# A gating bias moves from TensorE to VectorE, and the order of the branch products changes, in a two-block transformer in float32

### What is the reference?

```python
def sgu_branch(zu, zv, ln_g, ln_b, w_s, bias):
    zu = gelu(zu)
    zv = layer_norm(gelu(zv), ln_g, ln_b)
    zv = zv.reshape(bsz, seq // CHUNK, CHUNK, SGU_HEADS, SGU_HEAD_DIM)   # chunks of 128, 8 heads of 128
    sv = einsum('hts,bnshd->bnthd', w_s, zv) + bias.T[None, None, :, :, None]
    return zu * sv.reshape(bsz, seq, SGU_WIDTH)

def s5_branch(xa, ...):            # 512 channels, 32 groups, 64 complex states, both directions
    y = d * u + s5_scan(forward) + s5_scan(backward)
    y = gelu(y)
    return y * sigmoid(y @ w_glu)

proj = n @ w_in                    # xa, zu, zv and the two gates
ya, yb = s5_branch(xa, ...), sgu_branch(zu, zv, ...)
merged = sigmoid(gate_a) * (ya @ w_proj_a) + sigmoid(gate_b) * (yb @ w_proj_b)
h = h + merged @ w_out
h = h + memory_cross_attention(rms_norm(h), memn, w_q, w_k, w_v, w_xo)
h = h + swiglu(rms_norm(h))
# then the second block: two layers of local attention, a dense FFN, and a mixture of 8 experts
```

### What does the change do?

The one-row bias products go; VectorE adds the bias, copied to all partitions by one 512 KB load that is issued before the zu units are evacuated, to each gating unit in PSUM and then multiplies. The y products come right behind the gating products. Three chunks of w_proj_b follow, then w_glu, then the fourth chunk of w_proj_b, then w_proj_a. The plans of chunks and of units, and VectorE's order, follow suit.

```diff
-    c += [("k8", "w_proj_b", i) for i in range(4)]
-    c += [("k4", "s5_w_glu", 0)] + [("k4", "w_proj_a", i) for i in range(2)]
+    c += [("k8", "w_proj_b", i) for i in range(3)]
+    c += [("k4", "s5_w_glu", 0), ("k8", "w_proj_b", 3)] + [("k4", "w_proj_a", i) for i in range(2)]
...
     add("sgu", 4)
-    add("pb", 4)
     add("y", 4)
+    add("pb", 3)
     add("glu", 2)
+    u.append(("pb", 3))
     add("pa", 4)
...
-        sbias = yaT.rearrange("p a t -> p (a t)")
+        sbias = big[:, 8192:9216].rearrange("p (n m) -> p n m", m=P)
...
             pe.wait_ge(loads["sgu"], 16)
-            pe.wait_ge(loads["sbias"], 16)
             pe.wait_ge(ones_ready, 1)
             for u in range(4):
                 open_unit(pe, ("sgu", u))
                 for j in range(2):
                     hd = 2 * u + j
                     for b in range(TB):
-                        o = bank(("sgu", u))[:, j * TOK + b * P:j * TOK + (b + 1) * P]
-                        nc.tensor.matmul(o, zv[:, b, hd * P:(hd + 1) * P], sguT[:, hd, :], start=True, stop=False)
-                        last = nc.tensor.matmul(o, ones[0:1, :], sbias[0:1, hd * P:(hd + 1) * P],
-                                                start=False, stop=True)
+                        last = nc.tensor.matmul(bank(("sgu", u))[:, j * TOK + b * P:j * TOK + (b + 1) * P],
+                                                zv[:, b, hd * P:(hd + 1) * P], sguT[:, hd, :], start=True, stop=True)
                 close_unit(last, ("sgu", u))
-            evacuated(pe, ("sgu", 3))
-            for i in range(4):
-                form_a(("pb", i), ("k8", "w_proj_b", i), zuT)
-
             pe.wait_ge(scan_done, 1)
             evacuated(pe, ("kmat", 0))
             for q in range(4):
...
                 close_unit(last, ("y", q))
+            evacuated(pe, ("sgu", 3))
+            for i in range(3):
+                form_a(("pb", i), ("k8", "w_proj_b", i), zuT)
+
             pe.wait_ge(yg_ready, 4)
             form_a4("glu", ("k4", "s5_w_glu", 0), ygT, 0)
+            form_a(("pb", 3), ("k8", "w_proj_b", 3), zuT)
             pe.wait_ge(ya_ready, 2)
...
             free_unit(last, ("kmat", 0))
+
+            act.dma_start(big[:, 8192:9216], a["sgu_bias"].to_broadcast([P, D])).then_inc(loads["sbias"], 16)
...
-            act.dma_start(sbias[0:1, :], a["sgu_bias"]).then_inc(loads["sbias"], 16)
...
+            dve.wait_ge(loads["sbias"], 16)
             for u in range(4):
                 take_unit(dve, ("sgu", u))
+                gate = bank(("sgu", u)).rearrange("p (j b m) -> p j b m", j=2, b=TB)
+                link(V.tensor_tensor(gate, gate, sbias[:, 2 * u:2 * u + 2, :].unsqueeze(2).to_broadcast([P, 2, TB, P]),
+                                     op=ALU.add))
                 zs = zuT[:, 2 * u:2 * u + 2, :]
                 last = V.tensor_tensor(zs, zs, halves(bank(("sgu", u))), ALU.mult)
                 free_unit(last, ("sgu", u))
-            evacuated(dve, ("gb", 3))
-            for i in range(4):
-                take_unit(dve, ("pb", i))
-                gs = gbT[:, 2 * i:2 * i + 2, :]
-                last = V.tensor_tensor(gs, gs, halves(bank(("pb", i))), ALU.mult)
-                free_unit(last, ("pb", i))
...
                 free_unit(last, ("y", q))
+            evacuated(dve, ("gb", 3))
+
+            def times_pb(i):
+                take_unit(dve, ("pb", i))
+                gs = gbT[:, 2 * i:2 * i + 2, :]
+                free_unit(V.tensor_tensor(gs, gs, halves(bank(("pb", i))), ALU.mult), ("pb", i))
+
+            for i in range(3):
+                times_pb(i)
             for i in range(2):
                 evacuated(dve, ("glu", i))
                 ys = yaT[:, 2 * i:2 * i + 2, :]
                 V.tensor_tensor(ys, ys, ygT[:, 2 * i:2 * i + 2, :], ALU.mult).then_inc(ya_ready, 1)
+            times_pb(3)
```

### What did one profiled run look like?

How to read it: one execution, slowest core, us unless ns; L and a number is a source line. 1 busy time by engine, 2 the same in 40 slices (tenths; PEclk the granted TensorE clock), 3 DMA queues, 4 the chain that set the end, 5 groups by cost and what they waited for, 6 DMA issues and landing times.

```text
span 2303.9 us, 33192 instructions
## 1 busy us (share of the span) xinstructions
PE 2160.8 (94%) x12622; PEld 1886.0 (82%) x12622; DVE 1559.0 (68%) x1741; ACT 1193.2 (52%) x1203; POOL 9.8 (0%) x22
## 2 busy tenths in 40 slices
PE   6999998799989889998989899999999999999997
PEld 6888778699979688998968788888888888888885
DVE  6775125444554744445474788989898989989897
ACT  2311033344434824343481577777777777777775
POOL 0000000000000000000000000000000000000000
PEclk9999899899999999999999799999999999999998
DMA  7243233245554244555424498989898989989894
GB/s 294 93 149 143 73 121 116 73 166 187 192 205 165 76 145 175 190 184 201 165 74 147 194 372 347 364 343 366 344 366 352 363 344 363 365 345 364 352 358 165
DMA packets 76288, 541.50 MB, mean 235 GB/s; under 512 B 9121, under 2 KB 9265, under 8 KB 11810
## 3 DMA queue, kind: packets, MB, share of 16 engines
q1 hardware_dynamic: 72128, 524.32, 59.2%
q0 software_dynamic: 2080, 10.40, 1.3%
q10 hardware_dynamic: 1986, 5.41, 0.6%
HBM read 539.05 MB, written 1.05 MB: 234 GB/s over the span
## 4 chain that ended last, share of the span: by engine, by line
PE 88%; DVE 6%; ACT 4%; issue 2%; DMA 0%; DVEq 0%; ACTq 0%
PE psum L1173 13%; PE psum L817 11%; PE psum L1150 9%; PE psum L1154 9%; PE psum L1153 9%; PE psum L657 7%; PE psum L716 6%; PE psum L704 6%; PE psum L830 4%; PE psum L670 3%; PE psum L683 2%; PE psum L1116 2%; PE psum L1162 1%; ACT wp_h L1374 1%; PE psum L979 1%
## 5 line engine op out<-in xcount | busy, mean ns | idle before, releaser
L2169 DVE TENSOR_TENSOR w_l<-ring,w_h 128x2048 fp32r<-128x2048 f32 x338 | 773.4, 2290 | 115.9 <-ACT w_h L1360 109.2
L1360 ACT ACTIVATE w_h<-ring 128x2048 fp32r<-128x2048 f32 x338 | 647.6, 1916 | 139.5 <-PE psum L1150 96.1
L1150 PE MATMUL psum<-w_h,xe_h 128*128 128x512 f32 x896 | 360.1, 402 | 2.4 <-DVE xe_l L2253 2.4
L1154 PE MATMUL psum<-w_h,xe_l 128*128 128x512 f32 x896 | 350.8, 391 | 0.0
L1153 PE MATMUL psum<-w_l,xe_h 128*128 128x512 f32 x896 | 350.3, 391 | 0.0
L1820 DVE TENSOR_TENSOR wf_l<-ring,wf_h 128x2048 fp32r<-128x2048 f32 x66 | 151.2, 2291 | 156.9 <-ACT wf_h L1351 156.9
L1794 DVE TENSOR_TENSOR wp_l<-ring,wp_h 128x2048 fp32r<-128x2048 f32 x52 | 119.1, 2292 | 162.3 <-ACT wp_h L1374 162.3
L817 PE MATMUL psum<-xf_h,wf_h 128*128 128x256 f32 x704 | 201.2, 286 | 4.5 <-DVE xf_l L1812 2.5
L817 PE MATMUL psum<-xf_l,wf_h 128*128 128x256 f32 x704 | 200.9, 285 | 0.0
L817 PE MATMUL psum<-xf_h,wf_l 128*128 128x256 f32 x704 | 200.8, 285 | 0.0
L1150 PEld LDWEIGHTS psum<-w_h,xe_h 128*128 128x128 f32 x896 | 168.8, 188 | 38.3 <-DVE w_l L2169 4.0
(11 more groups left out here) (366 smaller groups left out, 3721.6 us busy)
## 6 DMA issues: line engine op xcount, KB each, us to landing
ring<-in_stream SPq DMA_DIRECT2D x499, 1024.0 KB, 5.3
big<-in_bc POOLq DMA_DIRECT2D x11, 512.0 KB, 7.0
big<-in_na_bias POOLq DMA_DIRECT2D x2, 2048.0 KB, 9.4
h<-in_x SPq DMA_DIRECT2D x1, 1024.0 KB, 7.2
big<-in_mem ACTq DMA_DIRECT2D x1, 1024.0 KB, 8.6
r_k<-in_sgu_ln ACTq DMA_DIRECT2D x1, 1024.0 KB, 22.5
big<-in_s_c ACTq DMA_DIRECT2D x1, 1024.0 KB, 29.7
out_dram<-ysum ACTq DMA_DIRECT2D x1, 1024.0 KB, 4.1
```

The costliest lines, as they stand in the source:

```text
L1150: first = nc.tensor.matmul(out, xe_h[:, k, :], wh[:, i, :], start=(k == 0), stop=False)
L1154: last = nc.tensor.matmul(out, xe_l[:, k, :], wh[:, i, :], start=False, stop=(k == KD - 1))
L1360: nc.scalar.activation(high, src, ACT.Copy).then_inc(w_high, 1)
L2169: V.tensor_tensor(low, src, high.bitcast(F32), ALU.subtract).then_inc(w_split, 1)
```

### How fast was the old version?

| what | before |
|---|---|
| median of 3 runs | 2312.81 us (2306.7 to 2315.01) |
| the profiled execution's own time | 2305.68 us |
| its span in the trace | 2303.9 us |
| mean granted TensorE clock | 0.968 |
| PE busy | 2160.8 us (94%) |
| DVE busy | 1559.0 us (68%) |
| ACT busy | 1193.2 us (52%) |
| PE in the chain that ended last | 88% |

### What was expected?

TensorE was taken to bound the stretch from 225 to 318 us. Gains of 17.5 (gating), 2.0 (w_proj_b), 1.40 and 0.6 us (around w_glu) sum to 21.5 us; less 3 us for the clock, 2294 us, range 2286 to 2307 us.

### Faster or slower?

Change in run time: -1.3%.

| | before | changed |
|---|---|---|
| median, first comparison | 2312.27 us (4 runs) | 2280.01 us (4 runs, 2277.76 to 2288.37) |
| ratio, 95% interval | | 0.9871 (0.9853 to 0.9889) |
| profiled execution: own time, span | 2305.68, 2303.9 us | 2288.37, 2286.6 us |
| last v product to first w_out product | 225.44 to 334.48: 109.04 us | 227.67 to 311.40: 83.73 us |
| behind that | 1969.42 us | 1975.20 us |

A forecast was written before the change was run, and what follows sets the result against it.

The forecast's parts named there:

- 16 products at 0.41 us take 6.6 us: Gating products: without the bias products, 6.6 us at full clock in place of 24.1 us, so 17.5 us less.
- 3 us taken off for a clock that would still dip: Deduction from the 21.5 us sum, since the sparse gating products may still pull the clock down for a while.
- y at half clock would double to 58 us: Strongest opposite case: clock stays 0.50 through y; its 29.2 us come near 58 us, kernel at about 2322 us.
- sparse products: Gating products after the change: they may still pull the clock down for a while; 3 us taken off.
- 2.0 us on the w_proj_b chunks: The w_proj_b products no longer start at half clock: 27.6 us in place of 29.61, 2.0 us back.
- 2.0 us for the two waits around w_glu: Waits of 0.6 us before w_glu and 1.40 us between w_glu and w_proj_a hide behind other work.
- The wait ahead of w_glu: Before w_glu: a wait of 0.6 us, claimed to be hidden by the change.
- Their price of about 0.7 us each: VectorE's four added passes, about 0.7 us each, fall under 29.20 us of y products, VectorE busy only 4.29 us.

### Why was the prediction only half right: the direction and the place held, the price of a product did not?

The forecast was 2294 us, 18.8 us less than before, with a range of 2286 to 2307 us. The change first measured 2280.01 us, below the range, and in six more runs 2286.37 us; by ratios it is worth 30 and then 25 us. The traces put 25.3 us in the stretch from the last v product to the first w_out product (109.0 to 83.7 us) and show no gain behind it.

**The main cause is the removal of the bias products with a single row.** The gating products took 21.66 us before and take 3.57 us now, 18.1 of the 25.3 us. It is not their number but their form that cost most. With the bias row loaded early and nothing else changed, the 32 products still took 18.9 us. When the 16 bias products then got 128 rows in place of one, with as many products, all 32 took 7.16 us, and the clock stayed at 1.00. With the bias part of the change alone, in the old order, the stretch was 19.7 us shorter.

**How the 18.1 us divide.** Before, at full clock, a product took 0.415 us, so 32 would be 13.3 us; the other 8.4 us of the 21.66 were the granted clock at 0.50 (1.2 GHz). With 128 rows the 32 cost 7.1 us, so the single row cost 6.1 us by itself, and 16 products fewer are 3.6 us. The 8.4 us hang on the form as well, since with 128 rows the clock did not fall.

**The step that failed: "16 products at 0.41 us take 6.6 us".** The prediction priced the bias products by their number. Its 0.41 us had been read in the alternation of a full-height and a single-row product and was carried over to full-height products alone. Those go at 0.223 us and take 3.57 us. The term was 3.0 us too small. The kernel before held a warning: its other full-height products, twice as wide, went at 0.43 us each (two records of 0.216), and a half as wide one should not cost the same. The Trainium skill, "TensorE: Matmul & The Clock Gate", section "LDWEIGHTS (loading the stationary operand)", says that the time of a weight load depends on the columns and not on the rows. The traces agree for the single load: at full clock it took 182 ns with one row and 188 ns with 128 rows beside it. The products still went at 0.415 us in alternation and 0.223 us with 128 rows throughout, so the length of a load does not explain the price.

**The second miss: 3 us taken off for a clock that would still dip.** The clock stayed at 1.00 through the gating and y products in both traces of the change. Behind this stood the fear that y at half clock would double to 58 us. With the new order alone, and the one-row bias products kept, y did begin at clock 0.50 and took 29.0 us, against 28.7 us in the change. The clock was back after about 4.3 us; but before that, one group of four products on the scan's states followed the other after 0.78 us, where in the change, at full clock, it was 0.79 us. So the pace of these products, the bulk of y, did not go with the clock there, and doubling it was the wrong price. No run had all of y at half clock.

**Both misses do not reach the first median.** With every term at its measured size the forecast would have been 2312.8 - 25.3 = 2287.5 us, inside the range. The first median lay 7.5 us below that, and this part no step of the prediction and no trace accounts for. In the 11 runs of the kernel before that stand beside the six later ones, the time goes with the granted clock from 2302.33 us at 0.970 to 2316.00 us at 0.963. In the eight traces of this case, all with the same code behind the stretch, the time behind it is 1969.4 to 1980.0 us, and that of the kernel before is the shortest. This spread is larger than the surplus, so how the first four runs fell is the likely reason; whether a part of the surplus was real is not settled below some 5 us. That the later median, 2286.37 us, falls just inside the range is luck, as the forecast gain was 6.5 us too small.

**What brought the clock down.** The prediction did not choose between idle time and sparse products. Taking the 1.63 us of idle time away alone left the drop in place, about 5.2 us into the alternating products, with no idle time in TensorE's records; making the bias products full-height removed it. So it was the alternation with single rows. Whether its slower pace or the few rows at work lowered the clock, and why a single row beside a full-height product is slow, stays open: between the weight loads there are pauses, which are absent at 128 rows, and single-row products in an unbroken series were not run.

**The small terms came near.** Forecast 2.0 us on the w_proj_b chunks, measured 1.8; forecast 2.0 us for the two waits around w_glu, measured 1.08 + 1.68. The wait ahead of w_glu had been put at 0.6 us, and was 1.0 us (from the last y product at 307.91 to 308.92 us). VectorE's four additions cost TensorE nothing: two ran under the gating products and two under y, and with the bias on TensorE instead, y took the same 28.7 us. Their price of about 0.7 us each did not hold under y, where the passes took 0.79 to 5.50 us; the slack was large enough. What the new order alone is worth is 5.3 us of the stretch: 0.77 for the wait for VectorE behind the gating products, 1.78 on the w_proj_b chunks, about 0.8 and 1.68 around w_glu, and 0.27 behind.

### What carries over to other kernels?

A bias added by a one-row matmul between full-height float32 products costs its neighbours too: here 0.415 us each in place of 0.223, and then half the clock. Give it all the rows (the bias on every partition against 1/128), or let VectorE add it where its passes lie under other TensorE work; with w_proj_b right behind the gating products, as in the old order, they did not all, and TensorE waited 2.9 us. When a duration is carried over to a kernel in which the neighbours change, look first for the same shape among like neighbours.

### What did the runs show of the hardware that was not expected?

The clock fell from 1.00 to about 0.50 after some 5.2 us of alternating full-height and single-row products, with the bias row loaded early and no idle time in TensorE's records, whose ends are modelled. A PE row without idle time is no sign that the clock holds.

VectorE and ScalarE slow down strongly under the y products, most of which read a moving operand with a stride in SBUF. From the timelines of the change, VectorE's and then ScalarE's (idle time ahead in brackets):

```profile
230.76 0.69 DVE L2012 TENSOR_TENSOR r_zu<-r_zu,psum 128x512 f32<-128x512 f32 x1
231.37 1.57 DVE L2009 TENSOR_TENSOR psum<-psum,big 128x512 f32<-128x512 f32 x1
232.97 5.50 DVE L2012 TENSOR_TENSOR r_zu<-r_zu,psum 128x512 f32<-128x512 f32 x1
...
239.10 4.74 DVE L2012 TENSOR_TENSOR r_zu<-r_zu,psum 128x512 f32<-128x512 f32 x1
```

```profile
246.35 2.54 ACT L1469 ACTIVATE memT<-memT 128x256 f32<-128x256 f32 x1 [0.58 <-DVE memT L2017]
...
260.57 0.42 ACT L1469 ACTIVATE memT<-memT 128x256 f32<-128x256 f32 x1 [5.45 <-DVE memT L2017]
```

The same product takes 0.69 us ahead of y and up to 5.50 us under it; in the second trace of the same kernel the two under y took 3.02 and 1.09 us, so the size goes with how the work happens to meet. The Gelu, which touches no PSUM, takes 2.54 us under y and 0.42 us behind it, and so it does in the kernel before. In these 2.54 us VectorE, GpSimd and the DMA engines did nothing; only TensorE ran beside it. The Trainium skill, "SBUF — State Buffer", section "Who interferes with whom", says that ScalarE and TensorE never wait for another engine in SBUF. The Gelu's row does not fit that in this stretch; VectorE's rows also read PSUM and do not bear on it. Which access collides was not tested. It costs nothing here, as TensorE sets the pace, but VectorE work placed under such products can take up to eight times as long (5.50 / 0.69).
